# Expert rows one by one instead of in pairs, with a row planner that charges attention units, gate chains and tile sums

## Chip, cores and metric

The kernel runs on one core of one Trainium2 chip. The metric is the device time of one execution in microseconds (us), the median of the runs; lower is better. The engines are called as in the profile: PE (matmul, with PEld for its weight loads), DVE (vector), ACT (scalar), POOL (which here only issues the gathers) and SP (which issues the weight loads).

## What is computed

Two layers of a token model over 256 context and 256 latent tokens of width 1024, everything in float32. Each layer mixes tokens (pooling, gated linear attention, latent attention, three gated branches, an output projection) and then runs an expert retrieval, `peer`, which is what the change is about:

```python
q = (xs @ wq).reshape(PEER_BLOCK, PEER_HEADS, 2, PEER_HALF)      # 128 tokens, 8 heads
s1 = jnp.einsum('nhd,hkd->nhk', q[:, :, 0], keys[0])
s2 = jnp.einsum('nhd,hkd->nhk', q[:, :, 1], keys[1])
t1, i1 = lax.top_k(s1, 16);  t2, i2 = lax.top_k(s2, 16)
...
top, j = lax.top_k(cand, 16)                                     # 16 experts per token and head
eid = jnp.take_along_axis(cid, j, axis=-1)
g = jax.nn.softmax(top, axis=-1)
a = jax.nn.gelu(jnp.einsum('nd,nhjd->nhj', xs, u[eid]))
return jnp.einsum('nhj,nhjd->nd', g * a, v[eid])
```

In layer 0 both streams go through it, in layer 1 only the latent tokens.

## The kernel before

**Passes.** The work is four passes over 256 tokens: pass 0 (context, layer 0), pass 1 (latent, layer 0), pass 2 (context, layer 1, only keys, values and states that the latents read) and pass 3 (latent, layer 1). Their dense matmuls come from the helper `mm` (L438). Weights come in "quads" of 1 MB, loaded by SP into 3 slots in passes 1 and 2, and into 7 in passes 0 and 3, where four slots of the expert ring are lent.

**Rows.** Passes 0, 1 and 3 each end in `queries`, which makes a group of 256 expert rows. A row J is one gather of 128 expert vectors, one per token of a tile (u and v together, 8 KB each, 1 MB in all), for one head and one rank. 128 rows make a tile, two tiles a group: rows 0 to 255, 256 to 511 and 512 to 767. A row goes through five steps: POOL issues its gather into slot J % 6 of `ring` (L1968) once row J - 6 is used; DVE multiplies and sums it with the tokens (L1494, `dot_done`); ACT makes the Gelu (L997), the weight (L1000) and a 64-column diagonal (L1007, `diag_ready`); PE adds it into two accumulators with four 64x64 by 512 matmuls (L452, `row_used`). At a tile's end the accumulators are copied out and turned back (`tile_sum`, L465) and added to the stream. Between rows DVE also picks the next unit's experts (`choose`), in the first eight rows of each sixteen.

**Order.** Every engine runs its instructions in the order in which they are written, so where a row stands among the dense matmuls of PE is fixed when the program is built. Group 0 may be placed beside pass 1, group 1 beside pass 2, and group 2 has nothing beside it but the end of pass 3's `queries` and six small transposes. A planner (`Plan`) keeps a modelled clock, `plan.now`: `mm` adds the time of a matmul, a transfer of 1 MB takes 2.5 us (`PER_LOAD`) and lands 2.0 us later (`LANDS`), transfers queue behind each other. After each step of dense work `breathe(hole)` (L492) is called; `hole` is modelled waiting time that a row may fill:

```python
end = plan.now + hole
while cur["next"] < cur["limit"] and plan.row(2 * cur["next"] + 1) + LAG <= plan.now + hole / 2:
    emit(cur["next"])
plan.now = max(plan.now, end)
```

`emit` (L470) places the next pair of rows, moves `plan.now` to at least landing + `LAG`, adds 0.2 + 2 x 0.95 us for the pair, and asks for the gathers six rows further on. The limit is the whole group: at the latest, the rest is placed in `queries` of pass 1 and at the end of pass 2. Holes are given in the linear attention (2.0 inside a unit, 3.0 ahead of each of its four units, L652) and 8.0 at two turns of passes; elsewhere the hole is 0. ACT and DVE place their rows by PE's log (`rows_before`), up to two or three pairs ahead of it.

**Names in the order rows.** `h_even` and `h_odd` are the normalised activations of a pass, `weights` and `ring` hold quads, `scratch` and `gla_work` the work of the linear attention, `dr` its gates, `h2tok` the tile sums, `topk_work` the diagonals.

Of the kernel before, what the change touches and what calls it, by code (L numbers as in the profile page):

```python
# [54 lines left out]
GROUP_PAIRS = GROUP_ROWS // 2  # L55
TILE_PAIRS = TILE_ROWS // 2
UNIT_PAIRS = PTOP // 2
# [5 lines left out]
PER_LOAD, LANDS, LAG = 2.5, 2.0, 5.0  # L63
LEAD_CHOICE = 10.0

# [4 lines left out]
TURN_FROM, TURN_EVERY, TURN_LAG = 24, 4, 2  # L70
# [83 lines left out]
def build(nc, d, cnt, logs):  # L154
# [6 lines left out]
    with ctx:  # L161
# [167 lines left out]
        def first_pair(g):  # L329
            return g * GROUP_PAIRS  # L330

        def turns_at(m):

            return first_pair(GROUPS - 1) + TURN_FROM + m * TURN_EVERY

        def tile_end(k):

            return (k + 1) * TILE_PAIRS + 4

        def rows_beside(p):  # L340

            return 0 if p.beside is None else first_pair(p.beside + 1)

        def rows_of_queries(g, q):

            return first_pair(g) + (2 * q + 1 if q < 3 else UNITS) * UNIT_PAIRS

        def reached(n, now, deep):

            if n % TILE_PAIRS == 0:  # L350
                deep = 1
            return placed.get(n - deep, (0, 0.0))[0] <= now
# [31 lines left out]
        def _(pe):  # L384
# [55 lines left out]
            def row_pair(n):  # L440
                for J in (2 * n, 2 * n + 1):
                    k, first = J // TILE_ROWS, J % TILE_ROWS == 0
                    if first and J:
                        for g in range(2):
                            pe.wait_ge(*at("evicted", "acc", k - 1, g))

                    pe.wait_ge(S["diag_ready"], J + 1)
                    for h in range(2):
                        out = slice(h * BLK, (h + 1) * BLK)
                        for g in range(2):  # L450
                            mine = slice(g * BLK, (g + 1) * BLK)
                            x = nc.tensor.matmul(acc[g][out, :], diag[mine, J % 4, :],  # L452
                                                 ring[mine, J % RING, D + h * 512:D + (h + 1) * 512],
                                                 start=first, stop=J % TILE_ROWS == TILE_ROWS - 1, skip_group_check=True)
                    x.then_inc(S["row_used"], 1)

            def tile_sum(k):

                for g in range(2):
                    pe.wait_ge(*at("evicted", "acc", k, g))  # L460
                for g in range(2):
                    b = job("yt", k, g, loose=True)
                    for c in range(4):
                        for h in range(2):
                            x = nc.tensor.matmul(b[:, c * P + h * BLK:c * P + (h + 1) * BLK],  # L465
                                                 sums(k, h)[:, c * P:(c + 1) * P], ident[:, g * BLK:(g + 1) * BLK],
                                                 start=True, stop=True)
                    full(x, "yt", k, g)

            def emit(n):  # L470
                landing = plan.row(2 * n + 1)
                placed_now[n] = (len(job_log), landing)
                plan.now = max(plan.now, landing + LAG) + 0.2
                row_pair(n)
                if n % TILE_PAIRS == 1 and n // TILE_PAIRS in (1, 2, 3):
                    tile_sum(n // TILE_PAIRS - 1)
                if n == 5 * TILE_PAIRS + 3:
                    token_sums(0)
                for J in (2 * n, 2 * n + 1):
                    plan.now += 0.95  # L480
                    if (J + RING) // GROUP_ROWS == J // GROUP_ROWS:
                        plan.gather()
                cur["next"] = n + 1
# [8 lines left out]
            def breathe(hole=0.0):  # L492

                end = plan.now + hole
                while cur["next"] < cur["limit"] and plan.row(2 * cur["next"] + 1) + LAG <= plan.now + hole / 2:
                    emit(cur["next"])
                plan.now = max(plan.now, end)
# [169 lines left out]
            def latent_attention(n, s):  # L667
# [37 lines left out]
                for m in range(len(au) + 1):  # L705
                    if m + 2 < len(au):
                        scores(m + 2)
                    if m < len(au):
                        turn(m)
                    if m and m % 2 == 0:  # L710
                        weigh(m // 2 - 1)
                    breathe()
# [6 lines left out]
            def gate_logits(p):  # L719
                n, i = p.n, p.i  # L720
                w = quad(i, "gate", k=2)
                pe.wait_ge(*at("evicted", "lr", n, 0))
                for dd in range(2):
                    for t in range(2):
                        b = job("z", n, dd, t)
                        x = mm(b[:, :], ranks[:, tokl(t)], w[:, dd, :], True, True)
                        full(x, "z", n, dd, t)
                    breathe()
# [193 lines left out]
            for p in PASSES:  # L922
# [24 lines left out]
                else:  # L947
                    cur["pace"] = 0.0
                    rows_until(first_pair(p.beside + 1))
# [15 lines left out]
            rows_until(first_pair(GROUPS))  # L965
# [13 lines left out]
        def _(act):  # L979
            cur = {"next": 0, "limit": 0}  # L980

            def row_pair(n):
                J = 2 * n
                u, j = divmod(J, PTOP)
                par = u % 2
                if n % TILE_PAIRS == 0 and n // TILE_PAIRS in (1, 2, 3):
                    tile_out(n // TILE_PAIRS - 1)
                if n == 5 * TILE_PAIRS + 2:
                    last_squares(0)
                if n == 5 * TILE_PAIRS + 6:  # L990
                    last_root(0)
                if j == 0:
                    act.wait_ge(S["wts_ready"], u + 1)
                m = n % 4 * 2

                act.wait_ge(S["dot_done"], J + 2)
                nc.scalar.activation(gel[:, m:m + 2], dots[:, par, j:j + 2], ACT.Gelu).then_inc(S["act_gelu"], 1)  # L997
                act.wait_ge(S["act_gelu"], 3 * n + 1)
                for c in range(2):
                    nc.scalar.activation(gelw[:, m + c:m + c + 1], gel[:, m + c:m + c + 1], ACT.Copy,  # L1000
                                         scale=wts[:, par, j + c:j + c + 1]).then_inc(S["act_gelu"], 1)
                if J >= 4:

                    act.wait_ge(S["row_used"], J - 2)
                for c in range(2):
                    act.wait_ge(S["act_gelu"], 3 * n + 2 + c)
                    nc.scalar.activation(diag[:, (J + c) % 4, :], ident_blk, ACT.Copy,  # L1007
                                         scale=gelw[:, m + c:m + c + 1]).then_inc(S["diag_ready"], 1)
                if j == 4 and u + 1 < GROUPS * 2 * UNITS and (u + 1) not in LEADS:
# [25 lines left out]
            def rows_until(n):  # L1035
                while cur["next"] < n:
                    cur["next"] += 1
                    row_pair(cur["next"] - 1)

            def rows_before(*key):  # L1040

                now, when = job_no.get(key, 0), full_at.get(key, 0.0)
                while cur["next"] < cur["limit"] and cur["next"] in placed:
                    n = cur["next"]
                    if placed[n][0] > now and not (placed[n][1] + DIAG_LAG <= when and reached(n, now, 2)):
# [299 lines left out]
            for p in PASSES:  # L1345
# [17 lines left out]
                else:  # L1363
                    rows_until(first_pair(p.beside + 1))
# [12 lines left out]
            rows_until(first_pair(GROUPS))  # L1377
# [9 lines left out]
        def _(dve):  # L1387
# [96 lines left out]
            def row_pair(n):  # L1484
                for J in (2 * n, 2 * n + 1):
                    u, j = divmod(J, PTOP)
                    if j == 0:
                        for m in range(2):
                            if u % UNITS == 0:
                                dve.wait_ge(*at("evicted", "ht", u // UNITS // 2, u // UNITS % 2, m))  # L1490

                    dve.wait_ge(gathered[J % RING], 16 * (J // RING + 1))
                    row = ring[:, J % RING, 0:D]
                    v.tensor_tensor_reduce(row, row, h2tok[:, u // UNITS % 2, :], 1.0, 0.0, ALU.mult, ALU.add,  # L1494
                                           dots[:, u % 2, j:j + 1]).then_inc(S["dot_done"], 1)
                    if u + 1 < GROUPS * 2 * UNITS and (u + 1) not in LEADS:
                        if j < PTOP // 2:
                            choose(u + 1, 2 * j)
                            choose(u + 1, 2 * j + 1)
                if n % TILE_PAIRS == 0 and n // TILE_PAIRS in (1, 2, 3):  # L1500
                    tile_out(n // TILE_PAIRS - 1)
                if n % TILE_PAIRS == 3 and n // TILE_PAIRS in (1, 2, 3):
                    add_tile(n // TILE_PAIRS - 1)
                if n == 5 * TILE_PAIRS:
                    last_sum(0)
                if n == 5 * TILE_PAIRS + 7:
# [44 lines left out]
            def rows_until(n):  # L1551
                while cur["next"] < n:
                    cur["next"] += 1
                    row_pair(cur["next"] - 1)

            def rows_before(*key):

                now, when = job_no.get(key, 0), full_at.get(key, 0.0)
                while cur["next"] < cur["limit"] and cur["next"] in placed:
                    n = cur["next"]  # L1560
                    deep = 2 if n % TILE_PAIRS == 3 else 3
# [359 lines left out]
            for p in PASSES:  # L1921
# [20 lines left out]
                else:  # L1942
                    rows_until(first_pair(p.beside + 1))
# [6 lines left out]
            rows_until(first_pair(GROUPS))  # L1950
# [173 lines left out]
```

## Time and profile before

| | us |
|---|---|
| median of 3 runs | 3447.25 (3441.25 to 3448.82) |
| profiled execution, device time | 3441.62 |
| its span in the profile | 3439.5 |
| lies around the span | 2.1 |
| granted PE clock, mean | 0.895 of 2.4 GHz |

The profile is of one execution. Its busy shares are means over stages that differ much: rows 2 below give them by stretch. The stretches are: pass 0 and the making of group 0 (0 to 580 us), the start of pass 1 (to 765), the rest of pass 1 (to 1467), `queries` of pass 1 and the start of pass 2 (to 1640), the rest of pass 2's dense work (to 1830), rows alone (to 2207), the start of pass 3 (to 2308), the rest of it (to 2729), its queries (to 2808), rows of group 2 (to 3426).

### The profile page before, as it was taken

What the parts mean: (1) busy time and instruction counts of PE and PEld (TensorE: products, weight loads), DVE (VectorE), ACT (ScalarE), POOL (GpSimd) and SP (SyncE); (2) the same over time, 40 slices, a digit from 0 to 9 for tenths busy, and PEclk for the clock granted to TensorE, in tenths of its full rate; (3) what the DMA queues carried; (4) which work ended last, traced back from release to release, by engine and by line L of the source; (5) the groups of instructions that cost most, each with busy time, mean ns of one, the idle gap of its engine ahead of it and who ended that gap; (6) DMA issues with size and microseconds to landing.
All of it is one profiled execution on the core that took longest, in us unless ns stands there. A gap on an engine that the chain in (4) does not pass through costs nothing.

```text
span 3439.5 us, 40717 instructions
## 1 busy us (share of the span) xinstructions
PE 2810.3 (82%) x15162; PEld 1750.6 (51%) x15162; DVE 1919.4 (56%) x4582; ACT 1111.6 (32%) x3213; POOL 853.5 (25%) x772
## 2 busy tenths in 40 slices
PE   8999998989888999888775555699999986655555
PEld 6777887655545666564431111278788841211111
DVE  4564764566676556456676766422300256666665
ACT  2232002343574455323533232232310123323222
POOL 0000001234332333223344444200000034444443
PEclk9999999999999999999898776899999987776776
DMA  8264764989998999879999999733144299999998
GB/s 327 99 208 148 289 239 169 369 339 373 373 358 329 417 421 420 336 299 371 404 372 420 415 412 412 308 111 110 57 152 151 73 376 414 411 419 403 411 415 335
DMA packets 151780, 1071.76 MB, mean 312 GB/s; under 512 B 16668, under 2 KB 19356, under 8 KB 23200
## 3 DMA queue, kind: packets, MB, share of 16 engines
q0 software_dynamic: 110592, 805.36, 57.8%
q1 hardware_dynamic: 40992, 263.82, 20.5%
q8 instruction: 120, 1.97, 0.2%
q14 instruction: 76, 0.62, 0.0%
HBM read 1068.06 MB, written 1.05 MB: 311 GB/s over the span
## 4 chain that ended last, share of the span: by engine, by line
PE 51%; DMA 26%; DVE 12%; ACT 6%; issue 3%; POOL 2%; SPq 0%; DVEq 0%; POOLq 0%; ACTq 0%
PE bank L438 38%; DMA ring<-in_experts,eid 25%; PE bank L452 11%; DVE ring L1494 5%; POOL ring L1968 2%; ACT topk_work L1007 1%; ACT topk_work L1000 1%; DMA ring<-in_quads 1%; ACT topk_work L997 1%; ACT L997 1%; DVE state L1729 1%; PE bank L465 1%; PE bank L687 0%; DVE topk_work L1464 0%; PE bank L568 0%
## 5 line engine op out<-in xcount | busy, mean ns | idle before, releaser
L1968 POOL DMA_INDIRECT ring<-in_experts,eid x768 | 853.3, 1111 | 2563.2 <-PE bank L452 1284.2
L452 PE MATMUL bank<-ring,topk_work 64*64 64x512 f32 x6144 | 975.0, 763 | 557.6 <-ACT topk_work L1007 544.3
L1494 DVE CUSTOM_DVE_ANT_0 ring<-ring,h2tok 128x1024 f32<-128x1024 f32 x768 | 937.4, 1225 | 589.1 <-DMA ring<-in_experts,eid 574.9
L452 PEld LDWEIGHTS bank<-ring,topk_work 64*64 64x64 f32 x6144 | 234.7, 158 | 1185.5 <-ACT topk_work L1007 878.3
L997 ACT ACTIVATE topk_work<-topk_work 128x2 f32<-128x2 f32 x384 | 78.0, 203 | 1139.9 <-DVE topk_work L1494 1132.6
L438 PE MATMUL bank<-h_even,weights 128*128 128x256 f32 (+1 forms) x1280 | 293.2, 388 | 4.4 <-ACT h_even L1080 4.0
L438 PEld LDWEIGHTS bank<-h_even,weights 128*128 128x128 f32 (+1 forms) x1280 | 240.9, 190 | 60.8 <-issue 22.8
L438 PE MATMUL bank<-h_odd,weights 128*128 128x256 f32 (+1 forms) x1008 | 228.3, 382 | 0.0
L1007 ACT ACTIVATE topk_work<-const,topk_work 128x64 f32<-128x64 f32 x768 | 225.6, 341 | 0.2 <-ACT topk_work L1000 0.2
L438 PEld LDWEIGHTS bank<-h_odd,weights 128*128 128x128 f32 (+1 forms) x1008 | 187.5, 189 | 49.9 <-issue 23.8
L1000 ACT ACTIVATE topk_work<-topk_work 128x1 f32<-128x1 f32 x768 | 184.6, 287 | 12.6
L438 PE MATMUL bank<-h_even,ring 128*128 128x256 f32 x736 | 163.6, 381 | 1.3 <-DVE h_odd L1752 1.1
L438 PEld LDWEIGHTS bank<-h_even,ring 128*128 128x128 f32 x736 | 138.9, 190 | 23.9 <-issue 5.0
L997 ACT ACT_TABLE_LOAD x100 | 128.3, 1283 | 22.3 <-DVE topk_work L1494 20.7
L1392 DVE COPY ab<-bank 128x256 f32<-128x256 f32 x92 | 38.7, 421 | 161.3 <-PE bank L438 161.3
L1054 ACT ACTIVATE ab<-bank 128x256 f32<-128x256 f32 x88 | 32.5, 383 | 266.1 <-PE bank L438 266.1
L438 PE MATMUL bank<-weights,h_even 128*128 128x256 f32 x512 | 114.5, 382 | 0.0
L438 PEld LDWEIGHTS bank<-weights,h_even 128*128 128x128 f32 x512 | 96.6, 191 | 19.7 <-issue 7.1
L1624 DVE SCALAR_TENSOR_TENSOR scores<-ring,scores 128x512 f32<-128x512 f32 x154 | 103.4, 747 | 0.0
L438 PE MATMUL bank<-ab,ring 128*128 128x256 f32 x448 | 99.1, 380 | 1.8 <-DVE ab L1883 1.3
L438 PE MATMUL bank<-ab,weights 128*128 128x256 f32 x416 | 94.7, 382 | 1.3 <-DVE ab L1883 1.3
L438 PEld LDWEIGHTS bank<-ab,ring 128*128 128x128 f32 x448 | 84.9, 190 | 14.0 <-DVE ab L1883 1.6
(252 smaller groups left out, 3243.6 us busy)
## 6 DMA issues: line engine op xcount, KB each, us to landing
weights<-in_quads SPq DMA_DIRECT2D x151, 1024.0 KB
ring<-in_quads SPq DMA_DIRECT2D x84, 1024.0 KB, 4.9
ring<-in_experts,eid POOLq DMA_INDIRECT x768
weights<-in_quads SPq DMA_DIRECT2D x6, 768.0 KB
ring<-in_quads SPq DMA_DIRECT2D x6, 768.0 KB, 4.5
weights<-in_quads SPq DMA_DIRECT2D x12, 256.0 KB
xT<-in_xT SPq DMA_DIRECT2D x2, 1024.0 KB, 11.7
out<-state SPq DMA_DIRECT2D x4, 256.0 KB, 5.3
```

Source lines behind the costliest of these rows:

```text
L438: return nc.tensor.matmul(out, lhsT, rhs, start=first, stop=last, **kw)
L452: x = nc.tensor.matmul(acc[g][out, :], diag[mine, J % 4, :], ring[mine, J % RING, D + h * 512:D + (h + 1) * 512], start=first, stop=J % TI ...
L465: x = nc.tensor.matmul(b[:, c * P + h * BLK:c * P + (h + 1) * BLK], sums(k, h)[:, c * P:(c + 1) * P], ident[:, g * BLK:(g + 1) * BLK], sta ...
L997: nc.scalar.activation(gel[:, m:m + 2], dots[:, par, j:j + 2], ACT.Gelu).then_inc(S["act_gelu"], 1)
L1000: nc.scalar.activation(gelw[:, m + c:m + c + 1], gel[:, m + c:m + c + 1], ACT.Copy, scale=wts[:, par, j + c:j + c + 1]).then_inc(S["act_ge ...
L1007: nc.scalar.activation(diag[:, (J + c) % 4, :], ident_blk, ACT.Copy, scale=gelw[:, m + c:m + c + 1]).then_inc(S["diag_ready"], 1)
L1054: x = nc.scalar.activation(out, b, ACT.Copy, scale=1.0 if scale is None else scale)
L1392: v.tensor_copy(out, b).then_inc(*mark(DVE_EV, ("evicted",) + key))
L1494: v.tensor_tensor_reduce(row, row, h2tok[:, u // UNITS % 2, :], 1.0, 0.0, ALU.mult, ALU.add, dots[:, u % 2, j:j + 1]).then_inc(S["dot_done ...
L1624: x = v.scalar_tensor_tensor(out=part[:, s, :], in0=w[:, kk, :], scalar=cT[:, c, s:s + 1], in1=part[:, s, :], op0=ALU.mult, op1=ALU.add)
L1729: x = v.scalar_tensor_tensor(out=state[:, dd, h, :], in0=state[:, dd, h, :], scalar=decay[:, u % 3, h, cc:cc + 1], in1=b[:, (h % 2) * DV:( ...
L1968: pool.indirect_dma_start(ring[:, J % RING, :], None, d["experts"], bass.IndirectOffsetOnAxis(eid[:, u % 2, j:j + 1], 0)).then_inc(gathere ...
```

## The change

Rows are handled one by one: `row_pair` becomes `row` on PE, ACT and DVE. ACT runs one Gelu, one weight and one diagonal per row, where it ran one Gelu for two rows, then both weights, then both diagonals. Limits, tile ends and the places of `tile_out`, `add_tile`, `last_sum` and the like are rewritten in rows, some of them one row off. The planner places one row at a time, adds 0.1 + 0.95 us for it, has `LAG` 4.0 instead of 5.0, and gets three new charges: a hole of 2.0 us after each attention unit, of 5.0 us after each half of the gate logits, and 2.0 us per `tile_sum`.

```diff
-PER_LOAD, LANDS, LAG = 2.5, 2.0, 5.0
+PER_LOAD, LANDS, LAG = 2.5, 2.0, 4.0
+UNIT_TAKES, GATES_TAKE, SUM_TAKES = 2.0, 5.0, 2.0
...
-            def emit(n):
-                landing = plan.row(2 * n + 1)
-                placed_now[n] = (len(job_log), landing)
-                plan.now = max(plan.now, landing + LAG) + 0.2
-                row_pair(n)
+            def emit(J):
+                landing = plan.row(J)
+                placed_now[J] = (len(job_log), landing)
+                plan.now = max(plan.now, landing + LAG) + 0.1
+                row(J)
...
-                for J in (2 * n, 2 * n + 1):
-                    plan.now += 0.95
-                    if (J + RING) // GROUP_ROWS == J // GROUP_ROWS:
-                        plan.gather()
-                cur["next"] = n + 1
+                plan.now += 0.95
+                if (J + RING) // GROUP_ROWS == J // GROUP_ROWS:
+                    plan.gather()
+                cur["next"] = J + 1
...
-                while cur["next"] < cur["limit"] and plan.row(2 * cur["next"] + 1) + LAG <= plan.now + hole / 2:
+                while cur["next"] < cur["limit"] and plan.row(cur["next"]) + LAG <= plan.now + hole / 2:
                     emit(cur["next"])
...
-                    breathe()
+                    breathe(UNIT_TAKES)
...
-                    breathe()
+                    breathe(GATES_TAKE)
...
-                act.wait_ge(S["dot_done"], J + 2)
-                nc.scalar.activation(gel[:, m:m + 2], dots[:, par, j:j + 2], ACT.Gelu).then_inc(S["act_gelu"], 1)
-                act.wait_ge(S["act_gelu"], 3 * n + 1)
-                for c in range(2):
-                    nc.scalar.activation(gelw[:, m + c:m + c + 1], gel[:, m + c:m + c + 1], ACT.Copy,
-                                         scale=wts[:, par, j + c:j + c + 1]).then_inc(S["act_gelu"], 1)
+                act.wait_ge(S["dot_done"], J + 1)
+                nc.scalar.activation(gel[:, m:m + 1], dots[:, par, j:j + 1], ACT.Gelu).then_inc(S["act_gelu"], 1)
+                act.wait_ge(S["act_gelu"], 2 * J + 1)
+                nc.scalar.activation(gelw[:, m:m + 1], gel[:, m:m + 1], ACT.Copy, scale=wts[:, par, j:j + 1]).then_inc(
+                    S["act_gelu"], 1)
```

What this makes of the order on PE, first in the linear attention of pass 1, between its second and third unit. Before, the rows of the stretch stand in small bundles (x24 is three pairs, four matmuls a row):

```order
L438 MATMUL bank<-ab,gla_work 128x256 x8
L452 MATMUL bank<-ring,topk_work 64x512 x24
L438 MATMUL bank<-state,gla_work 64x256 x4
L438 MATMUL bank<-scratch 128x128 x4
L604 MATMUL bank<-const,scratch 128x128 x4
L438 MATMUL bank<-const,dr 128x128 x4
L452 MATMUL bank<-ring,topk_work 64x512 x8
L438 MATMUL bank<-ab,gla_work 128x256 x4
L438 MATMUL bank<-state,gla_work 64x256 x4
L438 MATMUL bank<-ab,gla_work 128x256 x8
L452 MATMUL bank<-ring,topk_work 64x512 x24
```

The same place in the changed kernel:

```order
L438 MATMUL bank<-ab,gla_work 128x256 x8
L452 MATMUL bank<-ring,topk_work 64x512 x24
L438 MATMUL bank<-state,gla_work 64x256 x4
L452 MATMUL bank<-ring,topk_work 64x512 x316
L465 MATMUL bank<-const,h2tok 128x64 x16
L452 MATMUL bank<-ring,topk_work 64x512 x496
L438 MATMUL bank<-scratch 128x128 x4
L604 MATMUL bank<-const,scratch 128x128 x4
L438 MATMUL bank<-const,dr 128x128 x4
L438 MATMUL bank<-ab,gla_work 128x256 x4
```

All 203 rows that were left of group 0 (316 + 496 = 812 matmuls) and the first tile's sum now stand in one piece ahead of the third unit; no row stands behind it up to the queries of pass 1.

The second place is the gate logits of pass 2, again on PE. Before:

```order
L438 MATMUL bank<-weights,gla_work 128x512 x4
L452 MATMUL bank<-ring,topk_work 64x512 x8
L438 MATMUL bank<-weights,h_even 128x256 x8
L452 MATMUL bank<-ring,topk_work 64x512 x16
L438 MATMUL bank<-weights,h_even 128x256 x8
L452 MATMUL bank<-ring,topk_work 64x512 x8
L438 MATMUL bank<-const,dr 128x128 x4
```

and in the changed kernel:

```order
L452 MATMUL bank<-ring,topk_work 64x512 x24
L438 MATMUL bank<-weights,gla_work 128x512 x2
L452 MATMUL bank<-ring,topk_work 64x512 x308
L465 MATMUL bank<-const,h2tok 128x64 x16
L452 MATMUL bank<-ring,topk_work 64x512 x496
L438 MATMUL bank<-weights,h_even 128x256 x16
L438 MATMUL bank<-const,dr 128x128 x4
L438 MATMUL bank<-weights,h_even 128x256 x16
```

Here the last 201 rows of group 1 stand in one piece behind the gate logits, and the rest of pass 2's dense work behind them; before, 150 of the group's rows (x104 and x496) stood alone at the end of the pass.

On ACT a pair of rows before, and two rows in the changed kernel (L996, L998 and L1004 there are L997, L1000 and L1007):

```order
L997 ACTIVATE topk_work<-topk_work 128x2
L1000 ACTIVATE topk_work<-topk_work 128x1 x2
L1007 ACTIVATE topk_work<-const,topk_work 128x64 x2
```

```order
L996 ACTIVATE topk_work<-topk_work 128x1
L998 ACTIVATE topk_work<-topk_work 128x1
L1004 ACTIVATE topk_work<-const,topk_work 128x64
L996 ACTIVATE topk_work<-topk_work 128x1
L998 ACTIVATE topk_work<-topk_work 128x1
L1004 ACTIVATE topk_work<-const,topk_work 128x64
```

The first diagonal of two no longer stands behind the second row's dot. In the whole program ACT has 768 Gelus for 384, and 145 table loads for 232. The counts of matmuls, gathers, weight loads and DVE instructions are the same.

## Rows read from the trace of the kernel before

**Rows 1.** The page: busy share in 40 slices of the span (86 us each).

```profile
PE   8999998989888999888775555699999986655555
...
PEclk9999999999999999999898776899999987776776
DMA  8264764989998999879999999733144299999998
```

**Rows 2.** Busy us by stretch: PE, PEld, DVE, ACT, POOL; clock, DMA share, GB/s.

```profile
580.00:765.00 185.00, 164.55 (x927) 106.07 (x929) 103.40 (x254) 71.00 (x207) 52.17 (x46) 0.95 0.91 361
765.00:1467.00 702.00, 641.83 (x3592) 404.37 (x3586) 428.98 (x1067) 338.34 (x841) 226.83 (x204) 0.96 0.93 375
1467.00:1640.00 173.00, 149.41 (x829) 97.22 (x831) 103.27 (x277) 52.28 (x155) 49.99 (x46) 0.93 0.88 344
1640.00:1830.00 190.00, 144.66 (x834) 72.55 (x838) 133.22 (x331) 88.78 (x269) 79.72 (x66) 0.89 0.97 395
1830.00:2207.00 377.00, 213.87 (x1216) 51.80 (x1208) 248.34 (x601) 110.21 (x402) 159.16 (x144) 0.75 1.00 410
...
2308.00:2729.00 421.00, 409.94 (x1881) 345.77 (x1881) 85.95 (x200) 77.56 (x189) 0.00 (x0) 0.99 0.30 103
```

**Rows 3.** The same view: mixed rows and quads, and rows alone.

```profile
1100.00:1400.00 300.00, 284.35 (x1609) 186.78 (x1610) 171.66 (x423) 143.68 (x337) 102.34 (x94) 0.99 1.01 419
...
1900.00:2200.00 300.00, 169.66 (x940) 38.94 (x944) 195.66 (x471) 86.96 (x320) 132.42 (x118) 0.74 1.01 413
```

**Rows 4.** Waits from 1900 to 2200 us: who for whom, us, times, longest.

```profile
PEld bank L452 <- ACT topk_work L1007: 216.0, 90, 5.4
ACT topk_work L997 <- DVE topk_work L1494: 208.4, 59, 5.3
POOL ring L1968 <- PE bank L452: 155.9, 87, 5.0
```

**Rows 5.** Timeline of pass 1, 758 us, and start of its queries: start, us.

```profile
758.26 1.13 PE L438 MATMUL bank<-scratch 128*128 128x128 f32 x8
...
1463.35 6.93 PE L438 MATMUL bank<-h_odd,weights 128*128 128x256 f32 x31
```

**Rows 6.** Timeline of pass 3, the same two places.

```profile
2305.30 1.13 PE L438 MATMUL bank<-scratch 128*128 128x128 f32 x8 [0.56 <-DVE h_odd L1752]
...
2723.85 6.41 PE L438 MATMUL bank<-h_even,weights 128*128 128x256 f32 x23
```

**Rows 7.** Groups by line, 2850 to 3400 us, DVE: dots read out, mean ns.

```profile
L1494 DVE DVE_READ_ACCUMULATOR2_ANT topk_work<- 128x1 f32 x215 | 17.7, 82 | 0.0
```

**Rows 8.** Timeline of DVE in group 2: two dots in a row.

```profile
2841.46 1.23 DVE L1494 CUSTOM_DVE_ANT_0 ring<-ring,h2tok 128x1024 f32<-128x1024 f32 x1 [1.25 <-DMA ring<-in_experts,eid]
...
2843.95 1.23 DVE L1494 CUSTOM_DVE_ANT_0 ring<-ring,h2tok 128x1024 f32<-128x1024 f32 x1 [1.25 <-DMA ring<-in_experts,eid]
```

**Rows 9.** Busy in the rest of pass 2 by stretch: all engines, then L452 alone.

```profile
1662.00:1830.00 168.00, 126.62 (x746) 65.36 (x750) 122.27 (x306) 74.00 (x237) 71.38 (x59) 0.90 0.97 391
...
1662.00:1830.00 168.00, 65.25 (x468) 16.24 (x472) 0.90 0.97 391
```

**Rows 10.** Timeline of PE: last row of group 1, first projection of pass 3.

```profile
2207.33 3.48 PE L452 MATMUL bank<-ring,topk_work 64*64 64x512 f32 x16 [2.97 <-ACT topk_work L1007]
...
2224.29 7.87 PE L438 MATMUL bank<-h_even,weights 128*32 128x256 f32 x27 [4.03 <-ACT h_even L1080]
```

**Rows 11.** Timeline of pass 3, PE: one quad, 16 matmuls of two records each.

```profile
2316.74 7.14 PE L438 MATMUL bank<-h_even,ring 128*128 128x256 f32 x32 [0.56 <-DVE h_odd L1752]
```

**Rows 12.** The page's groups: gathers, Gelu, weight, diagonal; busy, mean ns.

```profile
L1968 POOL DMA_INDIRECT ring<-in_experts,eid x768 | 853.3, 1111 | 2563.2 <-PE bank L452 1284.2 <-DVE ab L1392 1180.0 <-issue 97.7
...
L997 ACT ACTIVATE topk_work<-topk_work 128x2 f32<-128x2 f32 x384 | 78.0, 203 | 1139.9 <-DVE topk_work L1494 1132.6
...
L1007 ACT ACTIVATE topk_work<-const,topk_work 128x64 f32<-128x64 f32 x768 | 225.6, 341 | 0.2 <-ACT topk_work L1000 0.2
...
L1000 ACT ACTIVATE topk_work<-topk_work 128x1 f32<-128x1 f32 x768 | 184.6, 287 | 12.6
```

## Prediction before the run

> **What bounds the kernel now.** I read the slices of the page first, to see which of two resources is full where. In pass 0 and pass 3 PE is at 8 to 9 tenths and DMA at 1 to 4 in most slices of pass 3; where rows stand alone PE falls to 5 and DMA is at 9 [rows 1]. The table by stretch makes that a sum. From 580 to 1467 us, where group 0's rows stand beside pass 1, PE is busy 806 of 887 us and the DMA share is 0.91 and 0.93: both are nearly full, and the overlap is what the stretch lives on. From 1830 to 2207 only rows are left and DMA is at 1.00. From 2308 to 2729 there is dense work alone: PE 410 of 421 us, DMA 0.30, nothing to gather [rows 2]. So the time is a chain of stages: some bound by transfers, some by dense matmuls, and two in which one hides the other. Anything that pulls a hidden part out of its cover is paid in full.
>
> How rows run when they are alone is told by the waits: POOL waits for PE's use of a slot, ACT for DVE's dots, PE for ACT's diagonals [rows 4], none of them busy all the time [rows 3]. The transfers set the pace: 118 gathers in 300 us are 2.54 us a row [rows 3], 215 dots in 550 us are 2.56 [rows 7]. I take 2.55 us. Successive dots of 2.49 us also occur [rows 8], and where quads and rows mix, DMA moves 419 GB/s against 413 [rows 3]; 1.049 MB at 419 GB/s is 2.50 us.
>
> **The change, part 1: 203 rows in one piece in pass 1.** The order shows it, and the planner's numbers tell why. A row now moves the modelled clock by 0.1 + 0.95 = 1.05 us beyond the wait for its landing, and a hole of 3.0 allows 1.5 more: 2.55 us, while the next row lands 2.5 us after this one. With no quad queued between, the loop in `breathe` never finds a reason to stop. Before it was 0.2 + 1.9 + 1.5 = 3.6 against 5.0 for a pair. The hole behind the gate logits (half of 5.0, with 1.05: 3.55) does the same in pass 2, the one behind attention (2.05) does not.
>
> At the third unit of pass 1's linear attention, 758.3 us now [rows 5], 46 rows were used (the bundles ahead of that place, counted in the order) and 210 are left. In the changed kernel these are used with PE standing between them. At 2.55 us they take 535.5 us; ends 2.49 (523) and 2.55, and I take 2.52 (529.2), the middle, because of part 3. Seven more rows are asked for ahead of this place; the idle of DMA up to 765 is 0.09 x 185 = 17 us [rows 2], so they fit in part: minus 0 to 17, I take 8. The last row of group 0 is used at 758.3 + 529.2 - 8 = 1279.5.
>
> Then the dense rest of pass 1 runs with nothing beside it. Its twin is pass 3, with the same code and the same sizes: from the same matmul at 2305.3 to the first matmul of the queries at 2723.9 it took 418.6 us without a row [rows 6]. I add 2 us for the clock, which is granted at 0.74 to 0.75 in stretches of rows alone and at 0.99 in dense ones [rows 2, 3]. So the queries of pass 1 begin at 1700, where they began at 1463.4 [rows 5]: **+236.8 us** (ends +220 and +252: rates of 2.49 and 2.55, with 17 and with none of the idle).
>
> **Part 2: 201 rows in one piece in pass 2.** Group 1 is as long as before, but the dense work behind the gate logits no longer hides in it. It is the work from 1662 to 1830: PE busy 126.6 us, of it 65.3 on rows, so 61.3 us dense [rows 9]. Alone it also waits on its chains (a decay on ACT, a product on DVE, a transpose, a state, four times over, and the norm of the compressed keys), which rows covered; in the mixed stretch it had 168 us. The bounds are 61 and 95, and I take 86: PE was idle for under 3% of pass 3's dense stretch [rows 2], but pass 2 has no attention matmuls between its chains, so I add some 6 us for each of four units. Against it stand savings ahead of the piece's end: three of six quads no longer load in it, 3 x 2.5 = 7.5 us; DMA was idle 0.12 x 173 + 0.03 x 190 = 26 us around group 1 [rows 2], mostly before its first row; of this 10 comes back (0 to 14); and 250 rows at 0.03 us less are 7.5 us. The step from the last row to pass 3's first projection, 17.0 us from 2207.3 to 2224.3 [rows 10], stays but for the row's own matmuls. Sum: 86 - 7.5 - 10 - 7.5 = **+61 us** (ends +24 and +88).
>
> **Part 3: single rows.** The first row of a pair had to wait for the second one's dot, about one row or 2.5 us; now its slot comes free that much earlier, so more gathers are in flight. ACT pays 384 more Gelus x 203 ns = 78 us in all [rows 12], and 203 + 287 + 341 ns = 0.83 us of work a row is far under 2.5: hidden while rows are alone. The 87 table loads fewer are those that rows forced between evictions; the twin in part 1 has none of them, so they are counted there. What is left is the rate. Nothing in this trace shows a ring fed row by row; it lies between 2.55 (DMA at 1.00 to 1.01 is already full) and 2.49 (it is the queue's depth that lacks), hence the 2.52 above. Group 2 has some 240 such rows: **-7 us** (0 to -14).
>
> The rule in the Trainium skill, DMA: Bandwidth & Descriptors, section Bandwidth, is that one 1 MB transfer reaches 341 GB/s and 16 MB reaches 425, so more bytes in flight give more rate. The traces agree in direction at most (413 to 419 GB/s). By 425 GB/s a row would take 2.47 us, and 700 rows at 0.05 us less would make the sum 35 us smaller; that is an estimate from that page and no end of my range.
>
> **Sum.** 236.8 + 61 - 7 = +291. On the profiled execution, 3441.6 us, that is 3732. The median of the runs is 5.6 us above it, so I predict **3738 us**. All low ends give 220 + 24 - 14 = +230 (3677), all high ends 252 + 88 = +340 (3787). They don't all come together.
>
> **Rivals.**
> 1. *Transfers bound everything from 580 to 2211, so where rows stand costs nothing, and single rows feed them better.* Then only the rate and the idle count: 700 rows x 0.03 to 0.06 us, 21 to 42 us, so about 3415. It decides if the dense work behind a piece costs under 30 us. Against it: 419 us of that work in pass 3 left DMA at 0.30 [rows 2, 6], and the next rows need its result. 2%.
> 2. *Single rows slow the ring.* Each has its own Gelu, with a wait before it, and PE gets rows one at a time at the low clock. The row loop is six slots deep and 6 x 2.55 = 15 us long; 0.1 us more a row on 640 rows alone is +64, against the -21 in my sum: 3823. For it: none of the engines' waits in [rows 4] is zero. Against: every engine has slack, PE 170 and DVE 196 of 300 us [rows 3]. 6%.
> 3. *The dense rest of pass 1 is slower than its twin*, since it has three slots for quads and pass 3 seven. 47 quads with 1 us of stall each are +47: 3785. Against: the 16 matmuls of one quad take 7.1 us [rows 11], and its load 2.5 us of DMA at the rate above. 7%.
> 4. *Pass 2's rest costs little*, near its 61 us of PE time (-25), and rows run at 2.49 (700 x 0.03 = -21): 3692. 10%.
> 5. The forecast, 3738, keeps 75%.
>
> **Range and chances.** The low end is 3690, just below rival 4's price, the high end 3790, which takes in rival 3; what is outside is rivals 1 and 2 and the tails of the others. A measurement of this kernel can tell about 0.2%, 7 us, from no change. Faster by more: 0.02 (rival 1). Within: 0.01. Slower by more: 0.97.
>
> **What would show it.** In the profile of the changed kernel: a stretch of some 520 us from about 765 with the PE clock near 0.74, PE at half and DMA at 1.0; behind it some 420 us with PE at 0.97 and DMA at 0.3; the first dot of group 1 near 1730 instead of 1494; then again some 510 us of rows alone, a dense piece of 80 to 95 us without POOL, and pass 3 beginning near 2520. Pass 3 and group 2 as long as now, less a few us. Part 3 is wrong if rows alone stay at 2.55 us or go above. The prediction as a whole is wrong if dense matmuls are found between the rows of either piece, or if the twin of pass 3 isn't one.

## The result, and the profile after

The changed kernel takes 3717.24 us (3714.03 to 3722.98, 4 runs) against 3448.03 us: a ratio of 1.0786, interval 1.0765 to 1.0807. The forecast was 3738 in a range of 3690 to 3790. Its profiled execution has a span of 3713.9 us against 3439.5, so 274.4 us are to be found in it.

The page's slices (93 us each here) answer to [rows 1]:

```profile
PE   8989999866666799998876666689999997666666
...
PEclk9999999976677799999976766699999998776666
DMA  8346739999999731445999999923214349999998
```

Two flat pieces with DMA at 9 and PE at 6 now stand at slices 9 to 13 and 22 to 26; behind the first come slices with PE at 9 and DMA at 1 to 4, where all of it used to be mixed. The table by stretch (PE, PEld, DVE, ACT, POOL busy; clock, DMA share, GB/s) answers to [rows 2]:

```profile
580.00:776.00 196.00, 168.04 (x940) 103.75 (x936) 111.71 (x282) 85.05 (x243) 59.80 (x53) 0.94 0.92 365
776.00:1287.00 511.00, 340.48 (x1671) 62.86 (x1672) 342.04 (x829) 206.38 (x657) 207.94 (x197) 0.68 0.99 410
1287.00:1706.00 419.00, 408.30 (x1877) 344.40 (x1876) 86.03 (x200) 79.11 (x190) 0.00 (x0) 0.99 0.33 114
1706.00:1925.00 219.00, 177.29 (x964) 105.51 (x962) 130.97 (x345) 87.25 (x237) 66.79 (x61) 0.89 0.89 360
1925.00:2426.00 501.00, 335.42 (x1645) 61.17 (x1646) 333.88 (x814) 201.14 (x647) 203.40 (x195) 0.68 0.99 409
2426.00:2498.00 72.00, 62.62 (x304) 52.76 (x303) 23.58 (x51) 21.13 (x67) 0.00 (x0) 0.93 0.19 65
```

The third and sixth line are the uncovered dense work: 419 us and 72 us with POOL at zero. The second and fifth are the pieces; in them the granted clock is 0.68 and PE is busy for two thirds of the time. The timeline of PE has the joints. Start and end of the first piece and start of pass 1's queries:

```profile
776.70 1.98 PE L452 MATMUL bank<-ring,topk_work 64*64 64x512 f32 x8 [4.49 <-ACT topk_work L1004]
...
1282.70 1.70 PE L452 MATMUL bank<-ring,topk_work 64*64 64x512 f32 x8 [1.37 <-ACT topk_work L1004]
1284.33 2.08 PE L438 MATMUL bank<-scratch 128*128 128x128 f32 x8
...
1703.94 4.35 PE L438 MATMUL bank<-h_odd,weights 128*128 128x256 f32 x14
```

End of the second piece, three of the four units of pass 2, and the first projection of pass 3:

```profile
2423.85 1.09 PE L452 MATMUL bank<-ring,topk_work 64*64 64x512 f32 x8 [0.56 <-ACT topk_work L1004]
2424.87 7.17 PE L438 MATMUL bank<-weights,h_even 128*128 128x256 f32 x32
...
2444.14 1.11 PE L604 MATMUL bank<-const,gla_work 128*128 128x128 f32 x4 [2.89 <-DVE gla_work L1685]
...
2450.48 0.66 PE L604 MATMUL bank<-const,scratch 128*128 128x128 f32 x4 [0.59 <-DVE scratch L1685]
...
2455.53 0.66 PE L604 MATMUL bank<-const,gla_work 128*128 128x128 f32 x4 [0.60 <-DVE gla_work L1685]
...
2496.57 3.65 PE L465 MATMUL bank<-const,h2tok 128*128 128x64 f32 x31 [1.01 <-DVE h2tok L1388]
...
2508.70 1.89 PE L438 MATMUL bank<-h_even,weights 128*32 128x256 f32 x4 [3.51 <-ACT h_even L1076]
```

Against [rows 5, 10] the queries of pass 1 start 1703.9 - 1463.4 = 240.6 us later, and pass 3's first projection 2508.7 - 2224.3 = 284.4 us later, so 43.8 us more. The remaining step, to 274.4 at the end, is -10.0: pass 3 and group 2 are that much shorter.

Rows alone have the rate that answers to [rows 7], in 550 us of group 2:

```profile
L1489 DVE DVE_READ_ACCUMULATOR2_ANT topk_work<- 128x1 f32 x218 | 18.0, 83 | 0.0
```

That is 2.52 us a row (218 dots in 550 us), where it was 2.56; DMA moved 418 GB/s in that stretch and 412 before.

### The profile page after: what moved, and what is told of

The parts are those of the page before. It is cut to its first block, busy times and chain, and to the rows that moved or that the text cites. A ratio compares the mean times of both kernels' runs of the same rounds, so it can differ in the third digit from the quotient of the medians.

```text
span 3713.9 us, 41395 instructions
## 1 busy us (share of the span) xinstructions
PE 3019.4 (81%) x15162; PEld 1734.8 (47%) x15162; DVE 1932.6 (52%) x4582; ACT 1197.3 (32%) x3510; POOL 815.7 (22%) x772
## 4 chain that ended last, share of the span: by engine, by line
PE 51%; DMA 31%; DVE 8%; ACT 6%; issue 3%; POOL 1%; SPq 0%; ACTq 0%; DVEq 0%; POOLq 0%
PE bank L438 41%; DMA ring<-in_experts,eid 31%; PE bank L452 8%; DVE ring L1489 4%; ACT topk_work L1004 1%; ACT topk_work L998 1%; DMA ring<-in_quads 1%; POOL ring L1963 1%; ACT topk_work L996 1%; ACT L996 1%; DVE state L1724 1%; PE bank L687 0%; ACT L1024 0%; PE bank L465 0%; PE bank L568 0%
## 5 line engine op out<-in xcount | busy, mean ns | idle before, releaser
L452 PE MATMUL bank<-ring,topk_work 64*64 64x512 f32 x6144 | 1191.5, 872 | 613.0 <-ACT topk_work L1004 582.0
L1963 POOL DMA_INDIRECT ring<-in_experts,eid x768 | 815.5, 1062 | 2875.5 <-DVE ab L1388 1652.4
L452 PEld LDWEIGHTS bank<-ring,topk_work 64*64 64x64 f32 x6144 | 210.5, 170 | 1546.5 <-ACT topk_work L1004 1453.3
L996 ACT ACTIVATE topk_work<-topk_work 128x1 f32<-128x1 f32 x768 | 155.2, 202 | 997.5 <-DVE topk_work L1489 996.4
L1004 ACT ACTIVATE topk_work<-const,topk_work 128x64 f32<-128x64 f32 x768 | 267.6, 348 | 72.8 <-ACT topk_work L998 1.5
L998 ACT ACTIVATE topk_work<-topk_work 128x1 f32<-128x1 f32 x768 | 226.2, 295 | 24.9
L1875 DVE TENSOR_TENSOR gla_work<-vv_ctx,bank 128x256 f32<-128x256 f32 x32 | 13.5, 421 | 196.5 <-PE bank L438 196.5
L1302 ACT ACTIVATE vv_ctx<-bank 128x256 f32<-128x256 f32 x48 | 18.4, 384 | 296.5 <-PE bank L438 296.5
L438 PE MATMUL bank<-ab,ring 128*128 128x256 f32 x448 | 99.1, 380 | 1.8 <-DVE ab L1878 1.3
```

The source lines that it names most:

```text
L438: return nc.tensor.matmul(out, lhsT, rhs, start=first, stop=last, **kw)
L452: x = nc.tensor.matmul(acc[g][out, :], diag[mine, J % 4, :], ring[mine, J % RING, D + h * 512:D + (h + 1) * 512], start=first, stop=J % TI ...
L996: nc.scalar.activation(gel[:, m:m + 1], dots[:, par, j:j + 1], ACT.Gelu).then_inc(S["act_gelu"], 1)
L998: nc.scalar.activation(gelw[:, m:m + 1], gel[:, m:m + 1], ACT.Copy, scale=wts[:, par, j:j + 1]).then_inc(S["act_gelu"], 1)
L1004: nc.scalar.activation(diag[:, J % 4, :], ident_blk, ACT.Copy, scale=gelw[:, m:m + 1]).then_inc(S["diag_ready"], 1)
L1302: nc.scalar.activation(gate_buf(n)[:, m % 8, :], b[:, 0:TS], ACT.Sigmoid).then_inc(*mark(ACT_EV, ("evicted", "gz%d" % br, n, c)))
```

## The experiments

All are given as ratios to the kernel before, measured on the same chip beside them. The first four ask what the pieces cost, and what is left without them.

**The planner bounded.** In `breathe`, the changed kernel's condition gets an end:

```diff
-... plan.row(cur["next"]) + LAG <= plan.now + hole / 2:
+... plan.row(cur["next"]) + LAG <= max(plan.now, min(plan.now + hole / 2, end)):
```

> The changed kernel with one condition of the planner bounded: a row may use half of the hole only as long as the modelled clock has not passed the hole's end. Single rows and all three new charges stay; the two pieces of 203 and 201 rows dissolve into bundles of one to three rows among the dense matmuls. Theory (the pieces are the whole loss, and single rows gain about 0.035 us a row): 3400 us, 3385 to 3425, faster than the kernel before (3448). Rival (single handling or the charges cost by themselves): 3700 or more. Rival (planner bounded, but its new charges place rows too early, so PE waits for landings among dense matmuls): 3450 to 3550.

Measured: 3489.95 us, ratio 1.0121 (1.0096 to 1.0146). The pieces are gone: from 1.0786 to 1.0121 is 0.0665, or 229 us. But it is not the 3400 us that I expected; it is slower than the kernel before. The theory that the pieces are the whole loss fell here by 90 us. The third alternative, rows placed too early, holds; whether it is the charges that place them so is tested below. PE's waits show it. In the kernel before, from 580 us to pass 1's queries at 1467 (who for whom, us, times, longest):

```profile
PE bank L452 <- ACT topk_work L1007: 73.5, 35, 7.1
```

and in the bounded kernel, from 580 to 1526:

```profile
PE bank L452 <- ACT topk_work L1004: 96.0, 46, 9.3
```

The same stretch is 59 us longer with the same work in it. Two windows (PE, PEld, DVE, ACT, POOL, clock, DMA as above), before and bounded, tell what it is made of:

```profile
580.00:1467.00 887.00, 806.37 (x4512) 510.44 (x4511) 532.38 (x1320) 409.35 (x1047) 279.00 (x250) 0.96 0.93 372
```

```profile
580.00:1526.00 946.00, 834.02 (x4503) 506.27 (x4502) 531.36 (x1315) 479.72 (x1179) 281.65 (x250) 0.95 0.87 348
```

PE's waits on diagonals are 22 us of it. PE's busy time for the same matmuls is 28 us longer, and one wait at the tile's end takes 7 us. It shows best from the last keys of pass 1 to its pooling projection, which is mostly attention:

```profile
1000.00:1200.00 200.00, 155.69 (x802) 82.77 (x801) 114.71 (x302) 114.60 (x255) 58.31 (x53) 0.88 0.76 287
```

Before, the same work took 155 us with the clock at 0.93 and DMA at 0.87:

```profile
966.00:1121.00 155.00, 133.89 (x735) 79.60 (x737) 107.85 (x288) 87.52 (x200) 48.51 (x45) 0.93 0.87 332
```

More rows stand in it, 52 for 44, and it takes 44 us more (199 for 155). PE stands still before rows that are not ready, 34.3 us for 19.7. The transposes behind them come late: ACT waits for them (L687) 35.3 us for 8.2. DMA idles, as POOL waits 141.6 us for PE to give back a slot, where it waited 99.1.

**One piece at a time.** The bound only from pass 2 on, or only up to pass 1:

```diff
+... <= (plan.now + hole / 2 if cur["pass"] < 2 else max(plan.now, min(plan.now + hole / 2, end))):
```

> The changed kernel with the planner bounded in pass 2 only: the piece of rows in pass 1 stays, the one in pass 2 is gone. Theory: the piece in pass 1 costs what it uncovers, so this stands about 240 us above the kernel with no piece and some 45 us below the changed kernel: 3640 to 3680. Rival (pieces are only costly together, or the second costs nothing): equal to the changed kernel, 3717.

> The changed kernel with the planner bounded in pass 1 only: the piece of rows in pass 2 stays, the one in pass 1 is gone. Theory: about 45 us (40 to 65) above the kernel with no piece, 3435 to 3475, and about 245 below the changed kernel. Rival (the second piece is nearly free since group 1 is bound by transfers anyway): within 10 us of the kernel with no piece.

Measured: 3681.05 us, ratio 1.0679 (1.0654 to 1.0705) with the first piece alone, and 3542.91 us, ratio 1.0285 (1.0249 to 1.0321) with the second alone. The first misses my range by 1 us, the second by 68. Over the bounded kernel they are 0.0558, 192 us, and 0.0164, 57 us; together 249 where both at once cost 229. So both pieces cost, and they add up but for 20 us: beside the first piece the second costs only 1.0786 - 1.0679 = 0.0107, 37 us. My expectations had the wrong base: they stood on 3400. In the trace of the changed kernel, against the kernel *before*, the first piece comes to 241 us. Against the bounded kernel, whose pass 1 is slow, it is less. I take the reason to be that a piece also removes its rows from the attention, where they hurt; no run separates this.

Some 10 of the 57 us are the clock. In the kernel with the second piece alone the rest of pass 2 (PE to POOL, clock, DMA as above) ran at a lower clock than in the changed one:

```profile
2246.00:2324.00 78.00, 70.82 (x284) 58.25 (x282) 23.44 (x51) 20.27 (x65) 0.00 (x0) 0.78 0.16 56
```

The dense work from 2243.5 to 2325.3 took 82 us, the same in the changed kernel 72 at 0.93. The difference stands in one place. In both kernels PE first works for 16 us at full clock, waits 2.9 us at the second unit, and goes on. Behind that wait this kernel's PE was at the lower of its two levels, 1.2 of 2.4 GHz, for 25 us in which it was busy without a gap; the changed kernel's was back at full clock almost at once. First this kernel, then the changed one, over the same work:

```profile
2263.00:2288.00 25.00, 25.00 (x81) 19.66 (x81) 11.32 (x26) 6.55 (x25) 0.00 (x0) 0.50 0.00 1
```

```profile
2445.00:2470.00 25.00, 23.81 (x127) 19.70 (x126) 14.80 (x35) 6.93 (x26) 0.00 (x0) 0.96 0.13 43
```

**Single rows on ACT alone**, in the kernel before, with its order on PE untouched:

```diff
-                act.wait_ge(S["dot_done"], J + 2)
-                nc.scalar.activation(gel[:, m:m + 2], dots[:, par, j:j + 2], ACT.Gelu).then_inc(S["act_gelu"], 1)
...
+                for c in range(2):
+                    act.wait_ge(S["dot_done"], J + c + 1)
+                    nc.scalar.activation(gel[:, m + c:m + c + 1], dots[:, par, j + c:j + c + 1], ACT.Gelu).then_inc(S["act_gelu"], 1)
...
```

> The kernel before, with ACT alone handling rows one by one (Gelu, weight, diagonal of the first row, then of the second). PE, DVE, planner and the order on PE are as before. Theory (the first row of a pair no longer waits for the second one's dot, so its slot comes free some 2.3 us earlier and the transfers run at 2.52 instead of 2.56 us a row where rows are alone): 10 to 20 us faster than before, 3428 to 3438, with 200 rows of group 2 at 2.52 us. Rival (the rate of rows alone is the transfers' own): 3448, rate unchanged at 2.56. Rival (384 more Gelus and their waits slow the ring): above 3455.

Measured: 3426.49 us, ratio 0.9935 (0.9910 to 0.9959), about 22 us faster. The window of group 2 from 2850 to 3400, before and with this edit:

```profile
2850.00:3400.00 550.00, 328.26 (x1822) 82.00 (x1814) 372.86 (x924) 173.63 (x613) 237.73 (x215) 0.72 1.01 412
```

```profile
2850.00:3400.00 550.00, 366.67 (x1850) 70.81 (x1842) 378.57 (x930) 231.76 (x732) 225.90 (x218) 0.68 1.01 419
```

218 gathers for 215, 419 GB/s for 412, at an unchanged DMA share of 1.01. So the busy share was full before too, and yet the transfers had room: with ACT's edit alone, which gives the first slot of each pair back earlier, they ran faster. The Trainium skill, DMA: Bandwidth & Descriptors, section Bandwidth, has 341 GB/s for a transfer of 1 MB and 425 GB/s for one of 16 MB. The gathers here lie between the two, and 425 GB/s was not reached. This is the gain of the change, and the planner has no part in it. Of the 15 us between the two profiled executions, 12 lie behind the start of pass 3.

**Is it `LAG` or the charges?** `LAG` is how long behind a landing the planner places the row. With single rows I reckoned a diagonal to be ready some 5 us after the landing, and the change set 4.0. Before it was 5.0 after the second landing of a pair, so 7.5 for the first row, by the planner's 2.5 us a transfer. Four kernels, all with the bound:

> The bounded planner with LAG 6.0 instead of 4.0, charges kept. In the bounded kernel a row's diagonal is ready about 5 us after its landing (3.9 to the dot, 1.1 to the diagonal), while the planner places it 4.0 after. Theory (LAG is too short for single rows, so PE reaches each row before its diagonal and waits): most of the 63 us between the bounded kernel (3490) and the ACT-only change (3426) goes: 3430 to 3450. Rival (the charges for attention, gates and sums place rows where there is no time): 3475 to 3490, little changed.

> The bounded planner with LAG 4.0 and UNIT_TAKES 0, so attention units are not charged; the other two charges stay. Theory (LAG is the cause): 3475 to 3490. Rival (the attention charge is the cause; attention to the end of the pooling projection took 199 us with 52 rows against 155 with 44 before): 3440 to 3455, that stretch back near 160 us.

> The bounded planner with LAG 6.0 and all three charges 0: single rows with a planner like that of before. Theory of LAG: as the same with charges, within 10 us. Theory of charges: clearly below it. Both: no more than the ACT-only change (3426), 3405 to 3430, since rows alone run at 2.52 us and no row is placed earlier than before.

> The bounded planner with LAG 4.0 and all three charges 0. Theory of LAG: 3465 to 3490. Theory of charges: 3405 to 3435.

| bounded planner | with charges | without |
|---|---|---|
| LAG 4 | 1.0121 (3489.95) | 1.0109 (1.0075 to 1.0142; 3484.05) |
| LAG 4, attention charge 0 | 1.0124 (1.0091 to 1.0157; 3487.17) | |
| LAG 6 | 1.0007 (0.9986 to 1.0027; 3445.49) | 0.9976 (0.9959 to 0.9993; 3434.66) |

It is `LAG`: 4 to 6 gives 0.0114 with and 0.0133 without charges, 39 and 46 us. The charges cost 0.001 at LAG 4, less than can be told, and 0.003 at LAG 6, 11 us, where the runs of the two kernels don't overlap. PE's waits in the same stretch, bounded kernel with LAG 6 (580 to 1481):

```profile
PE bank L452 <- ACT topk_work L1004: 59.1, 37, 8.9
```

The kernels with LAG 4, and LAG 6 with charges, came out in the ranges expected by the theory of `LAG`. For LAG 6 without charges (3405 to 3430) it was missed by 5 us, so more was to be had:

> The bounded planner with LAG 8.0, no charges. Theory (PE must not reach a row before its diagonal, and beyond that nothing is gained by waiting): the step from 4 to 6 gave 49 us; at 8 the waits of PE are nearly gone but rows are placed later, so some more are left for the end of pass 1: 3425 to 3440. Rival (the later the better, up to 8): below 3420.

> The bounded planner with LAG 8.0 and all three charges. Theory: with LAG long enough, the charges are right about waiting time that is there, and give back the rows that the longer LAG holds off: at or below the one without charges, 3415 to 3435. Rival (charges only cost): 5 to 15 us above the one without, as at LAG 6.

Measured: 0.9931 (0.9907 to 0.9955; 3412.98 us) and 0.9927 (0.9903 to 0.9951; 3414.44 us). The first is 12 us below my range, and its rival holds: later was better up to 8. The second is 0.6 us below. With the charges the waits are down again (580 to 1465), and the attention of pass 1 is back at 159 us with the clock at 0.98:

```profile
PE bank L452 <- ACT topk_work L1004: 39.4, 24, 5.2
```

```profile
957.00:1116.00 159.00, 139.93 (x796) 77.59 (x792) 109.83 (x292) 110.95 (x242) 57.24 (x50) 0.98 0.90 346
```

Each of the two beats both kernels, the one before and the changed one. The charges make no difference here that can be told. Nor does either beat the kernel before with ACT's edit alone, 0.9935 (0.9910 to 0.9959): a planner that places single rows, with `LAG` tuned, makes up for its own losses and adds nothing that these runs can tell. The waits aren't the whole account either: the kernel before waits 73.5 us in a stretch of 887 us, this one 39.4 us in 885, with PE busy 822 us instead of 806.

> The bounded planner with LAG 10.0 and all three charges. PE's waits for diagonals up to the queries of pass 1 were 96, 59 and 39 us at LAG 4, 6 and 8. Theory (a LAG beyond what PE waits for only defers rows): 3412 to 3430, no better than LAG 8 (3414), with waits near 30 us. Rival (waits go on falling and the time with them): 3395 to 3408.

Measured: 3439.58 us, ratio 1.0005 (0.9995 to 1.0015), with 35.2 us of waits. The optimum is passed, and more steeply than the 3412 to 3430 that I gave. In the kernels with charges and LAG 8 and 10, pass 2's dense work ends at about 1822 and 1824; with LAG 10, 355 rows are placed by then, with LAG 8, 364. The nine rows are still to come, 9 x 2.52 = 23 us, and pass 3 begins 22.5 us later (2243.15 for 2220.70, the start of that pass's first copy-out).

**The changed kernel with LAG 6 and no bound:**

> The changed kernel with LAG 6.0 instead of 4.0 and nothing else: the loop of the planner is not bounded. In its order the piece of pass 1 is gone (the landings fall otherwise against the holes), the one of pass 2 stays, 187 rows. Theory: the bounded kernel with LAG 6 (3445) plus the price of the second piece (53, measured at LAG 4): 3490 to 3505. Rival (the first piece's price lies in the LAG): 3650 or more.

Measured: 3478.76 us, ratio 1.0124 (1.0096 to 1.0152), 11 us under the range but far from the rival's 3650. One constant of the planner moved dissolves the piece of pass 1. Most of the other one stays, in two parts with a few quads between them, and costs 0.0117 over the bounded LAG 6 kernel, 40 us. The 2.55 against 2.5 us of the loop are the same in this kernel. So these two numbers alone don't make a piece: the loop must also meet a hole at which a row has landed in time, and a small shift of the landings decides that.

## Why the prediction was right, and where its sum was off

- *The order makes two pieces, and each uncovers its dense work.* Right, in place and in kind; the one-piece kernels show each alone.
- *First piece, +236.8 us.* Measured 240.6. The third unit begins at 1284.3 (forecast 1279.5). Two misses stand behind the 4.8 us: the piece of 203 rows begins at 776.7, 9 us later than the forecast's 758.3 + 7 x 2.52 - 8 = 767.9, so the idle that was to come back didn't; and it runs at 2.50 us a row, not 2.52, which gives back 4. The dense rest takes 419.6 us for 418.6 + 2 of the twin: using pass 3 as the price list for pass 1 held to 1 us. Three slots for quads or seven made no difference (rival 3).
- *Second piece, +61 us.* Measured 43.8; this is the term that was mis-sized. The savings ahead were right as a sum: the last dot of group 1 comes 713.6 us behind the first copy-out of the queries, before 738.8 (forecast -25, measured -25.2). The dense rest was put at 86 us with "some 6 us for each of four units" of chain waits. It took 71.7 (2424.9 to 2496.6). The lines above show why: PE waits 2.9 us once and 0.6 us twice, since quads and the neighbouring unit's matmuls stand between. PE was busy 62.6 us, near the 61 of the low bound. This is 14 of the 17 us. Most of the rest is the joint: from the last dot to pass 3's first projection it was 18.0 us, and beside the dense rest it is 14.2 now, as no pair of rows is left to add behind that dot. The prediction names this ("but for the row's own matmuls"), and its sum gives it nothing.
- *Single rows, 2.52 us a row and -7 us in group 2.* The rate was met to the second digit, and the edit on ACT alone shows the cause. Pass 3 and group 2 together gave -10.0. A sign that was named failed: the clock in rows alone was to be near 0.74 with PE at half, and it was 0.68 with PE busy for two thirds (335 of 501 us). It cost nothing that shows, since the rows ran no slower.
- *The sum.* +291 was forecast and +274.4 measured: 3.8 too little in the first piece, 17.2 and 3 too much in the others, so the misses partly cancel. Another 4 us is the step from the profiled execution to the median, put at 5.6 and 1.4 in fact.
- *Rivals.* That transfers bound everything (3415) is ruled out: 419 us with DMA at 0.33. That single rows slow the ring (3823) is ruled out by the ACT-only kernel. That pass 2's rest costs only its PE time, and rows run at 2.49 (3692), holds in part: the rest lies midway between its 61 us and the forecast's 86, the rate is 2.52.
- What the prediction didn't see at all, since the pieces hid it: `LAG` 4.0. It is a loss of its own, 39 to 46 us against LAG 6 and 67 (0.0121 + 0.0073 = 0.0194) against LAG 8. In the changed kernel far fewer rows stand among dense matmuls, so I take it to cost less there; the 4.5 us for which PE waits ahead of the first piece are part of it, and no run gives the whole. For the kernel without the pieces I expected a gain (3400), and it came out slower than before (3490): wrong in sign.

Why the best of the values tried is 8 and not the 5 us reckoned from landing to diagonal is not settled. A row's dot and diagonal wait on DVE and ACT behind other work in the mixed stretches, which would ask for more; no run here changed that work. Nor does a run move `LAG` in the kernel before with ACT's edit.

## What to carry to other kernels

When a program places hidden work by a modelled clock, look at the order it makes before anything else: once a placing loop whose own cost plus allowance (2.55 us) exceeds the supply's interval (2.5 us) has begun, nothing but other transfers stops it, and the dense work behind it loses its cover. Whether it begins can hang on one constant (here `LAG` 4 or 6). Price such a piece from a stretch of the same trace in which the uncovered work already runs alone. And place a row late enough that the in-order engine doesn't stand before it: too early by a few us cost here up to 67 us, and too late, in the kernel with LAG 10, one transfer interval for each row left over. Last, try the parts of a change one by one: here the edit on one engine alone (0.9935) gave all that the tuned whole gave.

## What was not expected of the hardware

The transfers had a busy share of 1.01 both at 412 and at 419 GB/s; the share didn't tell that 1.5% were missing, the rate did. And the clock behind a stretch of rows alone is not the same each time: the same 72 us of dense work, behind the same piece of 201 rows, was granted 0.93 in one kernel and 0.78 in another, where it took 10 us longer. In the slower one the clock stayed at 0.50 for 25 us in which PE had no gap. Why it came back so late there isn't shown.
